# Second layer in plain fp32 without split weights, 64-token operands paired on the array's column halves, ten more weight buffers

## The diff under test

The second layer no longer splits weights or activations: TensorE reads the raw pieces in fp32, so ACT, DVE and POOL do no splitting there. The operands of 64 tokens have 64 columns; consecutive contraction tiles go to PSUM partitions 0 to 63 and 64 to 127 in turn, and the two halves are added by a product with `fold` (two identity matrices on top of one another) or, for x, by the addition that was there. Only k, v and pool still use 128 columns. The memory of the first layer's split buffers becomes ten more weight buffers (`late`) in the second layer, where a load waits for the last use of that memory, or for TensorE to be done with the piece 19 before.

```diff
+LATE = 10
+RING = RAW + LATE
+LATE_ORDER = (3, 7, 0, 4, 1, 5, 2, 6, 8, 9)
...
-        w_hi = sb("w_hi", [P, SPLIT, PIECE], F32R)
-        w_lo = sb("w_lo", [P, SPLIT, PIECE], F32R)
...
-        x_hi = sb("x_hi", [P, KT, 4 * CH], F32R)
-        x_lo = sb("x_lo", [P, KT, 2 * CH], F32R)
-
-        a_hi = sb("a_hi", [P, FT, P], F32R)
-        a_lo = sb("a_lo", [P, FT, P], F32R)
...
-        gate_up_T = [work[:, 2 * BANK + i * HALF:2 * BANK + (i + 1) * HALF] for i in range(2)]
-        sigT, actT = ([work[:, 3 * BANK + (2 * i + j) * P:3 * BANK + (2 * i + j + 1) * P] for j in range(2)] for i in range(2))
+        sigT = [work[:, 3 * BANK + j * P:3 * BANK + (j + 1) * P] for j in range(2)]
...
+        fold = sb("fold", [P, CH])
...
+        with ExitStack() as first_layer:
+            def split(name, shape):
+                return first_layer.enter_context(nc.sbuf_tensor(name, shape, F32R))
+
+            x_hi = split("x_hi", [P, KT, 4 * CH])
+            x_lo = split("x_lo", [P, KT, 2 * CH])
+            w_hi = split("w_hi", [P, SPLIT, PIECE])
+            w_lo = split("w_lo", [P, SPLIT, PIECE])
+            a_hi = split("a_hi", [P, FT, P])
+            a_lo = split("a_lo", [P, FT, P])
+
+        x_own = sb("x_own", [P, KT, P])
+        act_own = sb("act_own", [P, FT, CH])
+        sb("filler", [P, KT * 6 * CH - KT * P - FT * CH])
+        late = sb("late", [P, LATE, PIECE])
...
+        def buffer_of(n):
+            if n < NP:
+                return n % RAW
+            at = (n - NP) % RING
+            return (NP + at) % RAW if at < RAW else RAW + LATE_ORDER[at - RAW]
+
+        def piece(n):
+            i = buffer_of(n)
+            return raw[:, i, :] if i < RAW else late[:, i - RAW, :]
+
+        def landed(n):
+
+            return 16 * sum(buffer_of(i) == buffer_of(n) for i in range(n + 1))
...
-                if n >= RAW:
+                if RAW <= n < NP + RAW:
 
                     sp.wait_ge(lo_dve, n - RAW + 1)
                     sp.wait_ge(lo_pool, n - RAW + 1)
-                for part, signal in zip(piece_parts(n), [loaded[n % RAW]] + late_loaded.get(n, [])):
-                    sp.dma_start(raw[:, n % RAW, part], source[:, part]).then_inc(signal, 16)
-
-            sp.wait_ge(heads_split, N_ATT)
+                elif NP + RAW <= n < NP + RING:
+
+                    i = LATE_ORDER[n - NP - RAW]
+                    user = NP - 1 if i >= 2 * SPLIT else max(m for m in range(NP) if m % SPLIT == i % SPLIT)
+                    sp.wait_ge(piece_done, user + 1)
+                elif n >= NP + RING:
+                    sp.wait_ge(piece_done, n - RING + 1)
+                for part, signal in zip(piece_parts(n), [loaded[buffer_of(n)]] + late_loaded.get(n, [])):
+                    sp.dma_start(piece(n)[:, part], source[:, part]).then_inc(signal, 16)
+
...
-                lead = 3 if l == 0 else 2
+                lead = 3
                 if l:
-                    for h in range(2):
-                        x_hi_half(e, h, P)
-                    split_hi(base + Q0)
                     square_and_root(e, P)
                 split_hi(base + Q0 + 1)
...
+                if l:
+                    a.wait_ge(rstd_own_ready, 1)
+                by = rstd[:, OWN:OWN + 1] if l else rstd[:, e:e + 1]
+                a.activation(z_q, b[1], ACT.Copy, scale=by).then_inc(q_scaled, 1)
                 a.wait_ge(pool_mapped, l + 1)
+                pool_out = act_own if l else a_hi
                 for w in range(NG):
                     c = C_SCALE + l * NG + w
-                    last = a.activation(a_hi[:, NT + w, 0:tokens], b[3][:, w * P:w * P + tokens], ACT.Copy, scale=cols[:, c:c + 1])
-                last.then_inc(pool_hi, 1)
+                    last = a.activation(pool_out[:, NT + w, 0:tokens], b[3][:, w * P:w * P + tokens], ACT.Copy, scale=cols[:, c:c + 1])
+                last.then_inc(own_pool_ready if l else pool_hi, 1)
...
+                def own_unit(u):
+                    a.wait_ge(piece_done, base + GU0 + 2 * u + 2)
                     if u == 0:
                         a.wait_ge(rstd_ready, e + 2)
                         a.wait_ge(rstd_low_ready, 1)
                     if u >= 2:
 
-                        a.wait_ge(act_turned, l * UNITS + u - 1)
+                        a.wait_ge(folded, u - 1)
                     a.activation(both[u % 2], b[4 + u % 4], ACT.Copy, scale=rstd[:, e + 1:e + 2]).then_inc(both_ready, 1)
 
-                def stacked_sigmoid(u):
-                    a.wait_ge(gate_up_added, u + 1)
-                    a.activation(sigT[u % 2], gate_up_T[u % 2][:, 0:P], ACT.Sigmoid).then_inc(sig_ready, 1)
-
-                def stacked_rounded(u):
-                    a.wait_ge(act_ready, l * UNITS + u + 1)
-                    a.activation(a_hi[:, 2 * u:2 * u + 2, 0:CH], actT[u % 2].rearrange("p (f t) -> p f t", f=2),
-                                 ACT.Copy).then_inc(act_hi, 1)
-
-                if STACKED[l]:
+                def own_sigmoid(u):
+                    a.wait_ge(folded, u + 1)
+                    if u >= 2:
+                        a.wait_ge(own_act_ready, u - 1)
+                    a.activation(sigT[u % 2], b[u % 2][:, 0:P], ACT.Sigmoid).then_inc(own_sig_ready, 1)
+
+                if l:
                     for u in range(UNITS):
-                        stacked_unit(u)
-                        if u >= 2:
-                            stacked_sigmoid(u - 2)
-                        if u >= 3:
-                            stacked_rounded(u - 3)
-                    split_hi(base + DN0 + 2)
-                    stacked_sigmoid(UNITS - 2)
-                    stacked_rounded(UNITS - 3)
-                    split_hi(base + DN0 + 4)
-                    stacked_sigmoid(UNITS - 1)
-                    stacked_rounded(UNITS - 2)
-                    split_hi(base + DN0 + 5)
-                    stacked_rounded(UNITS - 1)
-                for u in range(0 if STACKED[l] else UNITS):
+                        own_unit(u)
+                        if u:
+                            own_sigmoid(u - 1)
+                    own_sigmoid(UNITS - 1)
+                for u in range(0 if l else UNITS):
...
+                def own_act(u):
+                    v.wait_ge(own_sig_ready, u + 1)
+                    v.tensor_tensor(sigT[u % 2], b[u % 2][:, 0:P], sigT[u % 2], ALU.mult).then_inc(own_gate_ready, 1)
+                    v.wait_ge(own_gate_ready, u + 1)
+                    v.tensor_tensor(act_own[:, 2 * u:2 * u + 2, :], b[u % 2][:, P:2 * P].rearrange("p (f t) -> p f t", f=2),
+                                    sigT[u % 2].rearrange("p (f t) -> p f t", f=2), ALU.mult).then_inc(own_act_ready, 1)
+
+                if l:
                     for u in range(UNITS):
...
+            def arrived(n, part=0):
+                if part:
+                    pe.wait_ge(late_loaded[n][part - 1], 16)
+                else:
+                    pe.wait_ge(loaded[buffer_of(n)], landed(n))
+
+            def project_own(n, into, k0, k1, width):
+
+                pe.wait_ge(xg_ready, halves(3 if n >= NP + GU0 else 2, (k1 - 1) // (KT // 2)))
+                arrived(n)
+                for k in range(k0, k1):
+                    row = k % 2 * CH
+                    mm = pe.matmul(into[row:row + CH, :], x_own[:, k, 0:CH], piece(n)[:, (k - k0) * width:(k - k0 + 1) * width],
+                                   start=k < 2, stop=k >= KT - 2)
+                mm.then_inc(piece_done, 1)
+
+            def project_both(n, into, k0, k1, width):
+                pe.wait_ge(xg_ready, halves(2, (k1 - 1) // (KT // 2)))
+                arrived(n)
+                for k in range(k0, k1):
+                    mm = pe.matmul(into, x_own[:, k, :], piece(n)[:, (k - k0) * width:(k - k0 + 1) * width],
+                                   start=k == 0, stop=k == KT - 1)
+                mm.then_inc(piece_done, 1)
+
+            def accumulate_own(n, k0, last=False):
+                tiles = 4 // parts(n)
                 for part in range(parts(n)):
-                    columns_and_tiles = [(at // 2, at % 2) for at in range(part * tiles, (part + 1) * tiles)]
-                    pe.wait_ge(hi_ready, split_count(n, part))
-                    for h, k in columns_and_tiles:
-                        product(n, k0, h, k, a_hi, w_hi)
-                    ready(n, part)
-                    for h, k in columns_and_tiles:
-                        mm = product(n, k0, h, k, a_hi, w_lo, last=n == LAST)
-                    if n == LAST and part == parts(n) // 2 - 1:
-                        mm.then_inc(half_done, 1)
+                    arrived(n, part)
+                    for at in range(part * tiles, (part + 1) * tiles):
+                        h, k = at // 2, at % 2
+                        mm = pe.matmul(b[2 + h][k * CH:(k + 1) * CH, :], act_own[:, k0 + k, :], piece(n)[:, at * BANK:(at + 1) * BANK],
+                                       start=False, stop=last)
+                        if last and at == 1:
```

(176 more changed lines are left out.)

92 lines of the change are left out of this document (7 added, 85 removed).

## The program it belongs to

```python
def reference(x, w_in, w_o, attn_sink, rel_bias, pool_w, pool_scale, norm_mix, norm_ffn,
              w_gate, w_up, w_down, norm_final):
    # x: 1 x 512 x 1024, fp32; 2 layers; chunk 64; FF width 2816
    bias = _band_bias(rel_bias)
    for l in range(DEPTH):
        h = _rmsnorm(x, norm_mix[l])
        z = h @ w_in[l]                      # 1024 x 1280: q 512, k 128, v 128, pool 512
        q = z[..., :nq]
        k = z[..., nq:nq + nkv]
        v = z[..., nq + nkv:nq + 2 * nkv]
        p = z[..., nq + 2 * nkv:]
        a = _window_sink_attention(q, k, v, attn_sink[l], bias)   # a chunk sees itself and the one before
        m = _multiscale_pool(p, pool_w[l], pool_scale[l])         # trailing means over 2, 4, 8, 16 tokens
        x = x + jnp.concatenate([a, m], axis=-1) @ w_o[l]
        h = _rmsnorm(x, norm_ffn[l])
        x = x + (jax.nn.silu(h @ w_gate[l]) * (h @ w_up[l])) @ w_down[l]
    return _rmsnorm(x, norm_final)
```

## Baseline

| | us |
|---|---|
| median of 3 runs | 327.14 |
| range of the runs | 325.31 to 328.68 |
| span of the profiled execution, slowest core (core 2) | 331.1 |
| spans of the eight cores in it | 320.5 to 331.1 |
| PE busy | 270.9 (82%) |
| DVE busy | 263.3 (80%) |
| ACT busy | 219.4 (66%) |
| POOL busy | 219.0 (66%) |
| DMA | 90.92 MB, mean 275 GB/s |

### Profiler output for the unedited kernel

The page is one execution under the profiler, slowest core; times in us unless marked ns, Lnnn a source line. Parts: engine busy times, 40 slices in busy tenths (PEclk is TensorE's granted clock), DMA queues, the critical chain, the costliest instruction groups (busy, mean ns, idle before and its releaser), DMA issues.

```text
span 331.1 us, 3420 instructions; the slowest of 8 cores (320.5 to 331.1 us)
## 1 busy us (share of the span) xinstructions
PE 270.9 (82%) x1143; PEld 211.4 (64%) x1143; DVE 263.3 (80%) x252; ACT 219.4 (66%) x242; POOL 219.0 (66%) x104
## 2 busy tenths in 40 slices
PE   0199978989999999999998999778776766677681
PEld 0078865678888888888885886556554655445340
DVE  0974798389867676739999778369999999999893
ACT  3554868588676766668565658588867776645944
POOL 3592541539999899939996344639974466628792
PEclk9999999798888888888886888688979799999998
DMA  7999999999999999865999996637998777894001
GB/s 186 314 340 287 318 360 331 336 327 348 339 347 320 326 332 323 325 258 197 335 332 334 332 307 213 240 128 241 322 325 333 303 265 291 303 292 150 0 0 32
DMA packets 14476, 90.92 MB, mean 275 GB/s; under 512 B 1694, under 2 KB 2238, under 8 KB 4220
## 3 DMA queue, kind: packets, MB, share of 16 engines
q1 hardware_dynamic: 14332, 90.54, 80.6%
q0 software_dynamic: 128, 0.18, 0.4%
HBM read 90.36 MB, written 0.35 MB: 274 GB/s over the span
## 4 chain that ended last, share of the span: by engine, by line
PE 43%; DVE 37%; issue 8%; ACT 5%; POOL 4%; DMA 2%; ACTq 0%; DVEq 0%; POOLq 0%
PE banks L877 31%; DVE w_lo L616 22%; PE banks L902 7%; DVE work L796 5%; POOL w_lo L598 4%; ACT w_hi L400 3%; DVE work L790 2%; DMA cols<-in_cols 2%; DVE z L627 2%; PE banks L1037 1%; PE banks L978 1%; ACT x_hi L406 1%; PE banks L863 1%; DVE work L801 1%; PE banks L870 1%
## 5 line engine op out<-in xcount | busy, mean ns | idle before, releaser
L598 POOL TENSOR_TENSOR w_lo<-raw,w_hi 128x640 fp32r<-128x640 f32 (+2 forms) x90 | 211.2, 2370 | 99.8 <-ACT w_hi L400 99.8
L616 DVE TENSOR_TENSOR w_lo<-raw,w_hi 128x1408 fp32r<-128x1408 f32 (+2 forms) x90 | 173.0, 1950 | 29.1 <-ACT w_hi L400 28.9
L400 ACT ACTIVATE w_hi<-raw 128x2048 fp32r<-128x2048 f32 (+2 forms) x90 | 158.7, 1792 | 23.9 <-PE banks L877 11.0
L877 PE MATMUL banks<-w_hi,x_hi 128*128 128x512 f32 (+1 forms) x152 | 45.1, 428 | 17.6 <-ACT w_hi L400 15.7
L902 PE MATMUL banks<-w_lo,a_hi 128*128 128x512 f32 x120 | 37.8, 433 | 9.1 <-DVE w_lo L616 5.8
L877 PEld LDWEIGHTS banks<-w_hi,x_hi 128*128 128x128 f32 x152 | 30.1, 218 | 22.7 <-ACT w_hi L400 15.7
L1050 PE MATMUL banks<-w_lo,x_hi 128*128 128x512 f32 x88 | 27.6, 439 | 18.0 <-DVE w_lo L616 14.8
L877 PE MATMUL banks<-w_lo,x_hi 128*128 128x512 f32 (+1 forms) x152 | 41.8, 408 | 0.0
L902 PE MATMUL banks<-w_hi,a_hi 128*128 128x512 f32 x120 | 37.6, 432 | 2.5 <-DVE a_lo L767 1.5
L877 PE MATMUL banks<-w_hi,x_lo 128*128 128x512 f32 (+1 forms) x136 | 39.3, 419 | 0.0
L902 PEld LDWEIGHTS banks<-w_lo,a_hi 128*128 128x128 f32 x120 | 24.2, 210 | 19.8 <-DVE w_lo L616 9.4
(11 more groups left out here) (122 smaller groups left out, 202.9 us busy)
## 6 DMA issues: line engine op xcount, KB each, us to landing
raw<-in_w_gu SPq DMA_DIRECT2D x44, 1024.0 KB, 7.8
raw<-in_w_dn SPq DMA_DIRECT2D x18, 1024.0 KB, 6.7
raw<-in_w_in SPq DMA_DIRECT2D x10, 1024.0 KB, 8.6
raw<-in_w_o SPq DMA_DIRECT2D x8, 1024.0 KB, 7.8
raw<-in_w_dn SPq DMA_DIRECT2D x6, 512.0 KB, 6.0
raw<-in_w_dn SPq DMA_DIRECT2D x4, 256.0 KB, 7.0
x<-in_xT SPq DMA_DIRECT2D x1, 512.0 KB, 4.1
pool_w_sb<-in_pool_w SPq DMA_DIRECT2D x1, 512.0 KB, 19.7
```

Source lines behind the costliest of these rows:

```text
L400: a.activation(w_hi[:, n % SPLIT, part], raw[:, n % RAW, part], ACT.Copy).then_inc(hi_ready, 1)
L598: g_.tensor_tensor(w_lo[:, n % SPLIT, share], raw[:, n % RAW, share], w_hi[:, n % SPLIT, share].bitcast(F32), ALU.subtract).then_inc(lo_po ...
L616: v.tensor_tensor(w_lo[:, n % SPLIT, share], raw[:, n % RAW, share], w_hi[:, n % SPLIT, share].bitcast(F32), ALU.subtract).then_inc(lo_dve, 1)
L877: mm = pe.matmul(bank, left[:, k, at], right[:, n % SPLIT, (k - k0) * width:(k - k0 + 1) * width], start=start and k == 0, stop=stop and k ...
```

## Measured

The edit saved 11.9% of the run time.

| | before | after |
|---|---|---|
| median | 326.69 us | 287.85 us |
| range of the runs | 325.31 to 328.68 us (4 runs) | 287.73 to 297.03 us (4 runs) |
| ratio | | 0.881, 95% interval 0.877 to 0.884 |
| profiled execution, slowest core | 331.1 us (core 2) | 286.0 us (core 4) |
| profiled execution, all cores | 320.5 to 331.1 us | 282.7 to 286.0 us |

The kernel is 39 us faster. One of the four executions after took 297.03 us: two of its cores had a mean granted clock of 0.88 to 0.89 and ended at 294.5 and 295.2 us, the six others at 285.7 us or earlier.

What follows compares the result with a forecast made beforehand. With splitting gone, DMA (done near 283 us) and PE were left as limits; PE was summed from 218 us: units 53, x products 2, down pieces 20, to 293, plus 7 is 300 profiled, 298 us timed, range 287 to 314.

Steps and rivals of the forecast that it cites:

- VectorE was the limit: Second layer before the change: bound by splitting, with DVE busy 44.76 of 45 us from 255 to 300 us.
- The halves overlap: Second layer products: halves overlap, a piece takes about 1.85 us, a unit 4.8; otherwise 3.8 and 8.8, end about 362 us.
- The start of gate and up: Second layer: gate and up would begin at 218 us, against 222.7 us before.
- the attention stage: Before gate and up: k, v and pool in fp32 cost 3 us more, shorter waits for splits give 6 to 8 back.
- The limit at the end: Down products: PE's sum runs to 293 us and sets the end; the last weights land earlier, near 283 us.
- The forecast of the DMA: Loads after 175 us: 54.8 of 90.9 MB moved, the other 36.1 MB take 108 us at 333 GB/s, until near 283 us.
- From the last product to the end: End of the kernel: 7 us from the last matmul to the end, as before, giving 300 us in the profile.
- The ten more buffers: Second layer weight loads: the DMA holds 333 GB/s if the 19 buffers keep it going.
- The clock, and from the profile to the timed runs: Whole kernel: timed runs lie 4 us below the profile's 300 us, with 2 us left for a lower clock: 298 us.

## Afterwards

### Why the prediction was right, and where its sum was off

The main cause: in gate and up the second layer was held by VectorE, which spent its time on the splitting of weights and on small products that GpSimd's part of the splitting held up. The change removes the splitting, and the fp32 products that replace it overlap two by two on TensorE. A unit of gate and up (two pieces of weights) took 7.02 us before, with VectorE busy 44.76 of 45 us, and takes 4.62 us after. On a core that had nearly the same clock in the first layer with both kernels, that stage went from 72.6 to 49.6 us, 23.0 of the 35.2 us saved there. The prediction said 298 us (287 to 314); it took 287.85 us, less than 1 us above the lower edge. The cause and the direction were right, but the number is in the range partly by luck: TensorE alone would have been done some 20 us earlier than forecast (by the run in which half of the last loads were left out), and a wait for loads that the forecast had at nothing gave 7 of them back. The steps, one by one:

- **VectorE was the limit.** Right, and the splitting was dearer than its own instructions. In the chain of waits of the slowest core before, the same subtraction on VectorE comes again 7.01 us later, one unit on:

```profile
257.02 1.61 DVE w_lo L616
...
264.03 1.61 DVE w_lo L616
```

The subtractions are 3.15 us of that. Most of the rest is two products of 128x128 elements, about 1.6 us each. The timeline of VectorE and GpSimd on that core shows why they took so long:

```profile
286.63 1.66 DVE L796 TENSOR_TENSOR work<-work 128x128 f32<-128x128 f32 x1
288.32 1.51 DVE L801 TENSOR_TENSOR work<-work 128x128 f32<-128x128 f32 x1
...
297.86 0.28 DVE L796 TENSOR_TENSOR work<-work 128x128 f32<-128x128 f32 x1
298.18 0.29 DVE L801 TENSOR_TENSOR work<-work 128x128 f32<-128x128 f32 x1
```

```profile
285.86 3.82 POOL L598 TENSOR_TENSOR w_lo<-raw,w_hi 128x640 fp32r<-128x640 f32 x2 [3.17 <-ACT w_hi L400]
...
298.63 1.57 POOL L598 TENSOR_TENSOR w_lo<-raw,w_hi 128x640 fp32r<-128x640 f32 x1 [3.49 <-ACT w_hi L400]
```

The same instructions on the same operands took 1.66 and 1.51 us while GpSimd subtracted (285.86 to 289.68 us), and 0.28 and 0.29 us while it was idle (until 298.63 us). After the change, with GpSimd idle and one operand in PSUM, the first takes 291 ns. So it is GpSimd's splitting that stretched them, by some 2.6 us a unit, and not the place of the operand.

- **The halves overlap.** Right, and it is what the gain hangs on. The prediction read it from two small products (four records of 256 columns in 0.65 us instead of 0.99) and expected 1.85 us for a piece of four products; it took 1.79 us. By that row's own ratio a piece would take 2.5 us: that the overlap would be complete was assumed, and it came true. With all those products on one half, full-clock cores ended at 337.6 to 342.9 us, about 55 us later than with pairs on the same chip, and the kernel took 367.9 us where the one before took 333.6. A piece alone on one half took 3.58 us instead of 1.87 us. The Trainium skill, TensorEngine Tiling (Array Packing), Overview, gives "Up to 2×" for an operand of at most 64 columns; the two durations are a factor of 1.91. FP8 and Floating Point Precision, TensorE Precision Notes, in the Trainium skill says that true fp32 takes four passes; here one fp32 product of 512 columns on one half took 0.89 us and one fp32r product 0.23 us (the next four start 0.91 us after four), a factor of 3.9, which agrees if an fp32r product is one pass; no run here shows that.
- **The start of gate and up was mis-sized.** The prediction put it at 218 us; it came at 199.7 us on one core and 201.4 us on the slowest. About 5 of the 17 us on the slowest core were a misread row: the forecast started from 222.7 us as the start before, but that is a split on VectorE for a later piece, and TensorE had begun gate and up at 217.64 us:

```profile
217.64 1.34 PE L1050 MATMUL banks<-w_hi,x_hi 128*128 128x512 f32 x4 [0.85 <-DVE x_hi L638]
```

About 8 us were the first layer: it was read from the slowest core, whose clock was 0.81 at its end, and the first product of the second layer came at 177.7 us there before and at 169.5 us on the slowest core after. The last 3 us are the attention stage, 39.9 us from that product before and 31.9 us after: 8 us saved, where the prediction took a net 4 to 5 us. How much of it is shorter waits for splits and how much the clock (0.74 to 0.81 there before, 1.00 after) wasn't separated.

- **The limit at the end was the wrong one.** This is the step that failed. The sum went by TensorE, with its last product at 293 us, and took the DMA, done at 283 us, as hidden. With TensorE earlier the order turned: it waited for loads in the down products, which took 27.4 us instead of the 20.2 us that they take when half of their bytes are left out. In that run full-clock cores ended 7 us earlier, and TensorE waited for no load in the down products. The forecast of the DMA was close: the last load landed at about 278 us, as 56.5 MB instead of 54.8 had moved by 175 us and the rest went at some 340 GB/s instead of 333. From the last product to the end it was 6.7 to 6.8 us, as forecast.
- **The ten more buffers.** The forecast of the DMA was made on the condition that the 19 buffers keep it going. They did, but nine nearly do: without the ten more the load rate fell to 0.85 and 0.92 of the DMA's time for 30 us, and the end came 3 to 5 us later on full-clock cores. The buffers aren't where the time came from, although the kernel before had moved only 209 GB/s from 205 to 235 us with the same nine: there a buffer came free by the splitting.
- **The clock, and from the profile to the timed runs.** The prediction took the timed runs as 4 us below the profile, as before, and kept 2 us for a lower clock under the load. Neither held: the profiled execution after has 286.0 us on its slowest core and 287.75 us as its time, and its clock was higher than before (0.98 to 0.99 by core, against 0.83 to 0.97). The slowest core of before turned x for the second layer at 175.5 us where a core at full clock did at 165.3; those 10 us are why slowest against slowest shows 45 us, and the core that kept its clock 35. On another chip, cores 4 and 5 had a clock of 0.74 to 0.81 from 155 us on with the changed kernel too, and ended at 299.8 and 303.5 us, bound by TensorE. There the kernel before took 333.6 us and the changed one 305.49 us: 28 us saved, not 39. Why a core gets the lower level isn't settled by these runs.

### What to carry to other kernels

Where a vector engine is busy all the time to feed TensorE with split operands, price the plain fp32 product: with at most 64 stationary columns and neighbouring products on opposite column halves it costs 0.45 us per 512 columns here, and no splitting on the other engines. Adding the two halves costs TensorE another 1.04 us for each unit of 3.58 us. The pairing isn't an extra but the condition: the same products on one half made the kernel slower than with splits. And when the limit falls away, sum every remaining engine and the DMA to the end, by the stages of a core at full clock, as the second limit may be only a few us below the first. Then say what a lower clock would do: a kernel whose remaining limit is TensorE pays for it in full: at 0.81 a unit took 5.59 us for 4.62.

### What the runs showed of the hardware that was not expected

TensorE started matmuls out of program order across column halves: with four products on one half followed by four on the other, records of the later piece started at 287.60, 288.08 and 288.51 us, between records of the earlier piece at 288.02, 288.45 and 288.88 us, and sixteen records took 5.35 us, against 7.01 us on one half and 3.58 us strictly in turn. So a test that means to keep products apart has to keep them on one half all along. The Trainium skill, TensorE: Matmul & The Clock Gate, Part 3, says that matmuls keep the program's order in start and end; by these starts that doesn't hold here, and the measurement decides. Whether their ends keep the order can't be seen, as the ends in the trace are modelled.

A VectorE product of two SBUF operands, 128x128 in fp32, took 0.28 us with GpSimd idle and 1.5 to 1.7 us while GpSimd ran a subtraction of its own, in one and the same kernel. VectorE counts as busy in both cases, so its busy share before (44.76 of 45 us) held time in which it was held up by GpSimd.
